# Order of VectorE's and GpSimd's work in the mixing stage: recurrent scans right behind the first mask, gate products behind the second, from step 16 on instead of 31

**Profile.** How to read it: one execution, slowest core, us unless ns; L and a number is a source line. 1 busy time by engine, 2 the same in 40 slices (tenths; PEclk the granted TensorE clock), 3 DMA queues, 4 the chain that set the end, 5 groups by cost and what they waited for, 6 DMA issues and landing times.

```text
span 2275.7 us, 44487 instructions; the slowest of 8 cores (2263.6 to 2275.7 us)
## 1 busy us (share of the span) xinstructions
PE 1985.2 (87%) x15198; PEld 1170.0 (51%) x15198; DVE 1120.4 (49%) x1904; ACT 1107.8 (49%) x2168; POOL 488.6 (21%) x537
## 2 busy tenths in 40 slices
PE   4688999886679999999997889998747999999996
PEld 3345565553346666666653445654424666665543
DVE  5655665676543235234413567667764423532432
ACT  3746678777343035124304678887754312330321
POOL 1122234645401000000101012346460010000010
PEclk9799999997689999999998899999858999999998
DMA  9998887624527657858976112332253756795895
GB/s 200 252 144 92 94 101 121 95 64 122 126 38 100 87 82 146 145 75 151 107 96 110 46 20 20 62 77 56 52 138 88 107 77 84 124 162 75 131 169 90
DMA packets 314233, 234.68 MB, mean 103 GB/s; under 512 B 68704, under 2 KB 288928, under 8 KB 312992
## 3 DMA queue, kind: packets, MB, share of 16 engines
q0 software_dynamic: 263536, 148.34, 51.0%
q1 hardware_dynamic: 41120, 56.23, 8.4%
q10 hardware_dynamic: 9360, 27.26, 3.5%
HBM read 338.19 MB, written 39.06 MB: 166 GB/s over the span
## 4 chain that ended last, share of the span: by engine, by line
PE 74%; ACT 7%; DVE 6%; issue 6%; DMA 3%; POOL 2%; DVEq 0%; ACTq 0%; SPq 0%; POOLq 0%
PE psum L571 46%; PE psum L998 20%; ACT BUF L1491 1%; PE psum L785 1%; DMA ST<-x 1%; DMA RING<-mlp_w 1%; ACT H L1491 1%; PE psum L793 1%; DVE GPL L1034 1%; ACT GRS L1491 1%; POOL LRS L2066 1%; PE psum L765 1%; PE psum L813 1%; DVE TN L1031 1%; ACT LR L1491 1%
## 5 line engine op out<-in xcount | busy, mean ns | idle before, releaser
L571 PE MATMUL psum<-H,RING 128*128 128x384 bf16 (+2 forms) x2816 | 480.4, 333 | 23.3 <-ACT H L1491 21.8
L571 PEld LDWEIGHTS psum<-H,RING 128*128 128x128 bf16 x2816 | 276.6, 98 | 222.2 <-issue 30.9
L998 PE MATMUL psum<-A1Y,RING 128*128 128x384 bf16 (+2 forms) x2112 | 359.4, 331 | 9.1 <-DVE XT L1031 6.2
L1031 DVE SCALAR_TENSOR_TENSOR XT<-psum,MOD,XT 128x384 f32<-128x384 f32 (+2 forms) x176 | 104.3, 626 | 467.7 <-PE psum L998 406.3
L1491 ACT ACTIVATE TM<-psum 128x384 f32<-128x384 f32 (+2 forms) x352 | 175.5, 500 | 295.4 <-PE psum L571 151.5
L998 PEld LDWEIGHTS psum<-A1Y,RING 128*128 128x128 bf16 x2112 | 206.1, 98 | 160.1 <-issue 15.4
L1023 DVE TENSOR_TENSOR A1Y<-TM 128x384 bf16<-128x384 f32 (+2 forms) x264 | 149.5, 570 | 188.4 <-ACT TM L1491 188.1
L1023 DVE TENSOR_TENSOR GSC<-psum,CB 128x1024 bf16<-128x1024 f32 x108 | 131.7, 1220 | 84.5 <-PE psum L765 64.8
L1491 ACT ACTIVATE H<-XT 128x384 bf16<-128x384 f32 (+2 forms) x88 | 42.5, 525 | 266.7 <-DVE XT L1031 266.7
L1972 POOL DMA_DIRECT2D RING<-mlp_w x48 | 54.8, 1141 | 504.2 <-PE psum L998 341.0
L1969 POOL DMA_DIRECT2D RING<-mlp_w x48 | 42.2, 878 | 462.4 <-PE psum L571 339.6
(11 more groups left out here) (226 smaller groups left out, 3266.4 us busy)
## 6 DMA issues: line engine op xcount, KB each, us to landing
RING<-mlp_w POOLq DMA_DIRECT2D x96, 1024.0 KB, 9.5
AH<-ada_w POOLq DMA_DIRECT2D x40, 512.0 KB, 10.5
XT<-xs ACTq DMA_DIRECT2D x5, 3072.0 KB, 15.7
xs<-XL SPq DMA_DIRECT2D x8, 1152.0 KB, 20.9
xs<-XT ACTq DMA_DIRECT2D x3, 3072.0 KB, 19.3
ST<-x SPq DMA_DIRECT2D x16, 512.0 KB, 7.5
LXS<-xc SPq DMA_DIRECT2D x32, 256.0 KB, 3.3
out<-LASTB SPq DMA_DIRECT2D x16, 512.0 KB, 7.0
```

What stands on the lines that cost most here:

```text
L571: inst = e.matmul(out, lhsT=lhsT, rhs=rhs, start=(i == 0), stop=(i == len(pairs) - 1))
L998: inst = e.matmul(ps(b * 512, n), lhsT=v3(RING[i % NR], 256)[:, f % 16, kt * 128:(kt + 1) * 128], rhs=a1t(l, f, t0 - p0, n), start=(f == 0 ...
L1031: return e.scalar_tensor_tensor(out=out, in0=in0, scalar=sc, in1=in1, op0=op0, op1=op1)
```

**Starting point.**

- median of 3 runs: 2278.52 us
- profiled execution: 2277.28 us, span of its slowest core 2275.7 us
- spans of the 8 cores: 2263.6 to 2275.7 us, granted TensorE clock 0.929 to 0.933
- TensorE matmul busy: 1985.2 us (87%)
- VectorE / ScalarE / GpSimd busy: 1120.4 / 1107.8 / 488.6 us
- 385 to 450 us (layer 0, mLSTM steps): TensorE 58.06 of 65 us, VectorE 44.36, ScalarE 51.02, GpSimd 35.97
- 1500 to 1555 us (layer 1, mLSTM steps): TensorE 47.98 of 55 us, VectorE 40.41, ScalarE 45.95, GpSimd 31.89

**Task.**

```python
def rglru_scan(xc, h0, gate_w, gate_b, lam):          # both directions
    ...
    log_a = -LRU_C * r * jax.nn.softplus(-lam)
    a = jnp.exp(log_a)
    b = jnp.sqrt(-jnp.expm1(2.0 * log_a)) * (i * xc)
    a_cum, h = lax.associative_scan(_lin_combine, (a, b), axis=1)
    ...
# mLSTM, per chunk
    num = jnp.einsum('bnhls,bnshe->bnlhe', w, v) + jnp.einsum('bnhl,bnlhd,bnhde->bnlhe', e_in, q, C_prev)
    den = jnp.maximum(jnp.abs(den), jnp.exp(-m_row))
    h = num / jnp.moveaxis(den, 2, 3)[..., None]
# all three groups
    y = head_rmsnorm(y_raw, head_norm_g) * gate
```

**Patch.**

`DRAIN` goes from 31 to 16. For VectorE the scan of the RG-LRU piece then stands, in steps 17 to 30, right behind the first mask, the weighted values and a GLA item's `gated`; before it stood behind the second mask. `gated` of an mLSTM item, in steps 23 to 30, moves from between the first division and the second mask to behind the second mask and `lru_roots`. For GpSimd `lru_both` (the sum of the two directions and its square) moves ahead of the mLSTM sum `both(on, 0)` and of `lru_normed`. From step 31 on the order is what it was. The added `not is_gla` keeps a GLA item from being gated twice. No work is added or left out.

```diff
@@ -144,7 +144,7 @@
 
 NK = 20
 K0 = 16
-DRAIN = 31
+DRAIN = 16
 HALVES = [(0, h) for h in range(8, 24)] + [(1, h) for h in range(24)]
 NPAIR = 28
 
@@ -1387,7 +1387,7 @@
                     lru_scan(lk - 1)
                 if 0 <= lk < NK:
                     lru_roots(lk)
-                if 0 <= on - 1 < NF and n >= DRAIN:
+                if 0 <= on - 1 < NF and not is_gla(on - 1) and n >= DRAIN:
                     gated(on - 1)
                 if 0 <= n - 1 < NF and is_gla(n - 1):
                     queries(n - 1)
```

**Outcome.** New time over old: 1.0151, so slower.

The changed kernel takes 2314.82 us (median of 4 runs, 2310.77 to 2315.11) against 2278.2 us before: a ratio of 1.0151, 95% interval 1.0135 to 1.0167, so about 35 us slower. The profiled execution's slowest core has a span of 2313.6 us, against 2275.7.

The account below looks back on a forecast made before the run. TensorE, busy about nine tenths of the time, was taken to set the pace. Stalls of 24 us less 7 to 9 us of gain, 6.5 us in layer 1 and a few elsewhere left about 6 us: 2284.5 us (2275 to 2294).

Parts of the forecast that it names:

- the bank ties the update to the gate product: mLSTM steps: the first update takes the turned output's bank four places later, so it waits until the gate product reads it.
- Hardly half a microsecond of room: Step read before the change: gate product ended at 434.00, update began at 434.47, taken as slack.
- About 0.9 us: Roots' assumed time on VectorE, placed with the 1.22 us mask ahead of the gate product.
- 24 us of stalls in all: TensorE stands still about 1.7 us in each of seven two-half steps, 12 us a layer, 24 in all.
- The waits that would go in exchange: TensorE waits to set against the stalls: 7 to 9 us gained, 6.5 us in layer 1, a few elsewhere.
- The wait for the weighted values: Layer 0: TensorE's 5.3 us over five steps goes, as VectorE arrives about 1.4 us earlier.
- The wait for the norm factors (LRS): Layer 1: queries already wait 6.5 us in four steps ahead of the same update, so that much stall costs nothing.
- Smaller waits: 1.6 us for the square of summed directions goes; layer 1's mLSTM sum has only 0.9 us; a few us elsewhere.
- some 18: Taken off the stalls: 7 to 9 us of gain, 6.5 us in layer 1, a few for waits elsewhere.
- The strongest way to the other side: Earlier scan and GpSimd sum cut the next step's backlog: about 2272 us; chance 0.20 for faster by over 0.2%.

**Why the prediction had the direction right and the size wrong.**

The measured cause is this. In an mLSTM step VectorE's gate product reads the turned output from a PSUM bank of TensorE's ring, and the first state update is the next to take that bank. The change put the second mask and the roots ahead of the gate product, so TensorE stood still until the bank was read, 3.12 us in a step of layer 0. With only the gate product put back, the kernel took 2275.81 us, a ratio of 0.9995 (0.9968 to 1.0021) to the kernel before, where the change had 1.0151. With the whole change kept but the bank freed early, by letting the gate product read another tile (which leaves out the right result), it took 2264.86 us (0.9933). In both the granted clock came back too. Point by point:

- **That the bank ties the update to the gate product, and that this outweighs the moved scan: right.** Forecast was a slower kernel, at 2284.5 us (2275 to 2294); measured were 2314.82 us, outside the range.
- **"Hardly half a microsecond of room" between the gate product's end and the update: wrong.** In the step it was read from there was none. The gap is the hand-over itself, and it is the same wherever the product bounds the update: 0.47 us before (434.00 to 434.47), 0.47 in the changed kernel (443.26 to 443.73), 0.47 with the product put back, 0.47 with it latest. In eight of the 16 changed steps the update had waited for the product already before the change, starting 0.46 to 0.50 us behind its end; a ninth lay at 0.50 us without a wait, and the other seven started 1.0 to 3.1 us behind it, so these had 0.6 to 2.7 us of room. With the change 13 of the 16 wait for the product; of the other three, two have only one half, and so no second mask. The kernel with the bank freed early shows what was to be had there: it is some 15 us faster than the one before.
- **"About 0.9 us" for the roots: wrong.** In the step of layer 0 that the prediction read they took 1.65 us with the change, beside a GpSimd product that reads SBUF (440.79 to 442.05); the median of all forty in that trace, eight of them of half the size, is 0.684 us. Counted from the start of the first division, the gate product ended after 2.26 us before (431.74 to 434.00) and 4.97 us after (438.29 to 443.26). The difference, 2.71 us, is 1.13 us of mask and 1.57 us of roots, start to start. The prediction had 1.22 + 0.9 less half a microsecond of room, 1.7 us. The Trainium skill, page "SBUF — State Buffer", section "Who interferes with whom", says that a VectorE instruction with two inputs in SBUF contends with a GpSimd instruction that reads SBUF; the trace agrees, with these 1.65 us against 0.684.
- **24 us of stalls in all: too low.** TensorE's waits for the gate product, over the nine steps from the first mLSTM output on in both layers, rose from 13.7 to 44.1 us, by 30.4 us.
- **The waits that would go in exchange: put where they weren't.** The wait for the weighted values was to vanish, as VectorE would reach them earlier. It went from 5.3 to 4.6 us, although VectorE now had idle time ahead of them: in the step behind the stall TensorE's scores start at 450.57, the mask at 451.03, the weighted values at 452.18, and the turned output at 453.71. The mask starts 0.46 us behind the scores, and so it did before the change (426.50 and 426.96 us): that chain starts from TensorE's own scores, and no backlog was in it that a scan moved away could shorten. The wait for the norm factors (LRS), of which all 6.5 us were taken off, went only to 5.1 us. Smaller waits (the square of the directions, the mLSTM sum, copies on ScalarE) did shrink, so that all the others together gave back 10.3 us, where the prediction took off some 18, and the idle time rose by 20.1 us.
- **The clock was left out of the sum, without a reason: wrong, and the largest of the missing terms.** For the same matmuls TensorE was busy 14.7 us longer, with the granted clock at 0.82 and 0.86 over these stretches, against 0.89 and 0.93. In one step 32 matmuls of the values took 3.29 us, where before they took 1.95. The two levels are 1.2 and 2.4 GHz, and the mean falls as more time is spent at the lower one. For the 4.6 us ahead of the stop of 3.12 us TensorE had worked nearly without a break at a granted clock of 1.00; behind it the granted clock was 0.50 for 3.3 us, the lower level. With the gate product put back it was 0.96 and 0.93 over the same steps, and with the bank freed early 0.92 and 0.94, so the clock was lost to the stalls. The Trainium skill, page "TensorE: Matmul & The Clock Gate", section "Why this matters for your kernels", advises against idle gaps between bursts of matmuls, since the clock falls in them; the trace agrees, with 3.29 us behind a stop for what took 1.95. With idle time (20.1) and clock (14.7) the two stretches account for 34.8 of the span's 37.9 us; the other 3 us lie outside them and were not traced to a cause. So the prediction's 24 of stalls less 18 of gains and nothing for the clock, 6 us, stands against 30.4 less 10.3 plus 14.7, and those 3.
- **The strongest way to the other side, that earlier scans and sums would take off a backlog and bring 2272 us:** on its own, with the gate product back, that part is worth nothing that can be measured (2275.81 us, 0.9968 to 1.0021). In layer 0 its profiled core (core 3, against core 5 before) was 6.8 us shorter over the stretch, 122.13 against 128.94 us, but 6.7 us of that were busy time at a higher granted clock (0.96 against 0.89) and not a shorter wait.

**What to carry to other kernels.**

When a reader of a rotating buffer is moved back, look up who takes that buffer next, and on which engine. If the reader's end and the taker's start already lie one hand-over apart in the trace (here 0.47 us, whatever the load), there is no slack in that step, and what is put ahead is paid for. Look at every step and not at one: here that held in half of them. Add for TensorE what it loses in clock behind each stall; here that was 14.7 us on top of 20.1 us of idle time. The bank freed early, by giving the late reader another source, was worth more than any order of the instructions tried here: a product that reads a copy in SBUF would have to pay for that copy, which wasn't tried.

**What was not expected of the hardware.**

- The hand-over from a VectorE instruction's listed end to the matmul that waits for it was 0.46 or 0.47 us in each of six steps of five kernels, and 0.46 to 0.56 us in all 13 of the changed kernel's steps in which the update waited for the gate product.
- The profile names the releaser of a wait by what ended last, and named GpSimd's GDF or MH, or ScalarE's QC or GRS, where VectorE's gate product was the one that bound: the constant 0.47 us told them apart. Of the 13.7 us of such waits in the kernel before, only 7.7 bear the product's name.
- The lower clock came behind a stop half as long, too: in layer 1 of the changed kernel the granted clock was 1.00 up to and in a stop of 1.55 us that ended at 1564.61 us, then 0.76 for 2.6 us and 0.50 for the 1.8 us after them.
- VectorE's f32 instructions in SBUF stretched beside GpSimd: the roots from 0.684 to 1.65 us, and the scan from 1.27 to 2.19 us in the kernel with the late gate product alone. The Trainium skill, page "SBUF — State Buffer", section "Who interferes with whom", describes the port pair that the two engines share, as an exclusive lock; these numbers agree that the one in front holds the other up: GpSimd's product began 0.16 us ahead of the roots and ended 1.10 us into them, and the roots took 0.97 us longer.
